# Moving the gates' exponentials, the gates and the sums of output products to later slots in a decoder trunk with gathered experts

## What was changed

ScalarE issues the exponentials of round R + 1 behind its slot k = 9 of round R and no longer behind k = 8; VectorE issues the first half of the gates of round R + 1 at k = 11 and no longer at k = 10. VectorE's sums of the attention's two output products move from slots 91 and 93 to 92 and 94, and its sum of the convolution's first output product from slot 89 to 91. The second one stays at slot 94. No operation is added, dropped or resized.

```diff
@@ ScalarE, the slot loop @@
                 weigh_slot(n)
-                if k == 8 and R + 1 < PHASES * ROUNDS:
+                if k == 9 and R + 1 < PHASES * ROUNDS:
                     peer_exp(R + 1)
@@ VectorE, beside_attention @@
-                if s in (91, 93):
-                    mix_out(1, (s - 91) // 2)
+                if s in (92, 94):
+                    mix_out(1, (s - 92) // 2)
@@ VectorE, beside_conv @@
-                if s == 89:
+                if s == 91:
                     conv_out(t, 0)
                 if s == 94:
                     conv_out(t, 1)
@@ VectorE, the slot loop @@
                     for part_ in ROUTE_AT.get(k, ()):
                         route(R + 1, part_)
-                    if k == 10:
+                    if k == 11:
                         gates(R + 1, 0)
                 if R and k == 1:
                     gates(R, 1)
```

## What the kernel has to compute

```python
def peer_ffn(hn, w_q, subkeys, u_tab, v_tab):
    ...
        q = (xc @ w_q).reshape(PEER_TOKEN_CHUNK, PEER_HEADS, 2, PEER_D_HALF)
        s = jnp.einsum('thcd,hcnd->thcn', q, subkeys, preferred_element_type=jnp.float32)
        s_top, i_top = lax.top_k(s, PEER_TOPK)
        cand = s_top[:, :, 0, :, None] + s_top[:, :, 1, None, :]
        ...
        g = jax.nn.softmax(best, axis=-1)
        u = u_tab[idx]
        act = jax.nn.gelu(jnp.einsum('td,thkd->thk', xc, u), approximate=False)
        v = v_tab[idx]
        return jnp.einsum('thk,thkd->td', (g * act).astype(v_tab.dtype), v)

def reference(...):
    ...
    for layer in range(DEPTH):
        hn = rms_norm(h, norm_mix[layer])
            ...
        h = h + mix
        h = h + peer_ffn(rms_norm(h, norm_ffn[layer]), ...)
    return rms_norm(h, norm_final)
```

## Where the time went without the edit

| | |
|---|---|
| time, median of 3 runs | 1539.68 us (1538.32 to 1680.3) |
| profiled execution: time, span | 1540.95 us, 1539.1 us |
| VectorE, TensorE, ScalarE, GpSimd busy | 71%, 67%, 40%, 39% of the span |
| moved by DMA | 610.78 MB, mean 397 GB/s |
| of it by the gathers' queue | 536.90 MB |
| chain that ended last | DMA 36%, TensorE 22%, VectorE 21%, issue 12%, ScalarE 6% |

### Its profile

One profiled execution on the slowest core, in us unless ns is written; L12 is line 12 of the kernel. 1 busy time (PEld: TensorE's weight loads), 2 busy tenths in 40 slices (PEclk: granted clock), 3 DMA queues, 4 the chain that ended last, 5 costly groups with the idle time before them and its releaser, 6 DMA issues.

```text
span 1539.1 us, 21021 instructions
## 1 busy us (share of the span) xinstructions
PE 1034.6 (67%) x6816; PEld 524.7 (34%) x6816; DVE 1088.3 (71%) x2934; ACT 616.4 (40%) x1856; POOL 607.6 (39%) x516
## 2 busy tenths in 40 slices
PE   9998866677566678676867667567678644444543
PEld 4645432333334355332344345233235301101100
DVE  5447668777426789999656779599776676666784
ACT  2423445542324435555244435355434423333321
POOL 0014435453323445443433355244444444444441
PEclk9999987668777788876987799566788755555555
DMA  9559999999999999999999999999999999999996
GB/s 396 188 195 406 411 374 420 419 389 406 420 418 416 418 418 415 420 417 397 399 416 416 399 409 419 420 417 401 395 420 399 406 419 419 420 419 420 419 420 280
DMA packets 96426, 610.78 MB, mean 397 GB/s; under 512 B 10966, under 2 KB 19414, under 8 KB 26044
## 3 DMA queue, kind: packets, MB, share of 16 engines
q0 software_dynamic: 73728, 536.90, 85.0%
q1 hardware_dynamic: 21628, 72.22, 12.1%
q10 hardware_dynamic: 960, 0.31, 0.1%
HBM read 608.34 MB, written 1.05 MB: 396 GB/s over the span
## 4 chain that ended last, share of the span: by engine, by line
DMA 36%; PE 22%; DVE 21%; issue 12%; ACT 6%; POOL 2%; SPq 0%; DVEq 0%; POOLq 0%; ACTq 0%
DMA ring<-table_dram,idx 33%; PE bank L657 8%; DVE ring L1733 8%; PE ypsum L657 6%; PE qpsum L657 5%; ACT L1137 2%; DVE arena L1616 2%; DMA arena<-heads_dram 2%; POOL ring L650 2%; PE spsum L657 1%; ACT wts L1137 1%; DVE topi L1665 1%; ACT ring L1137 1%; ACT gel L1137 1%; DMA ring<-w_in_dram 1%
## 5 line engine op out<-in xcount | busy, mean ns | idle before, releaser
L650 POOL DMA_INDIRECT ring<-table_dram,idx x512 | 607.4, 1186 | 909.4 <-PE ypsum L657 653.2
L1733 DVE CUSTOM_DVE_ANT_0 ring<-xns,ring 128x1024 f32<-128x1024 f32 x512 | 622.7, 1222 | 315.3 <-DMA ring<-table_dram,idx 302.8
L657 PE MATMUL ypsum<-ring,wts 128*32 128x256 f32 x4096 | 421.6, 505 | 450.6 <-ACT wts L1137 444.2
L1137 ACT ACTIVATE gel<-dot 128x1 f32<-128x1 f32 x512 | 103.4, 202 | 759.9 <-DVE dot L1733 737.6
L657 PEld LDWEIGHTS ypsum<-ring,wts 128*32 128x32 f32 x4096 | 99.5, 125 | 697.6 <-ACT wts L1137 635.7
L1137 ACT ACTIVATE wts<-gident,gel 128x32 f32<-128x32 f32 x512 | 164.8, 322 | 17.5
L1137 ACT ACT_TABLE_LOAD x83 | 106.5, 1283 | 5.3 <-issue 3.8
L657 PE MATMUL qpsum<-arena,hT 128*128 128x256 f32 (+1 forms) x420 | 95.5, 416 | 5.5 <-DMA arena<-heads_dram 5.1
L1616 DVE SCALAR_TENSOR_TENSOR arena<-arena,cols 128x128 f32<-128x128 f32 x300 | 88.2, 344 | 0.6
L657 PE MATMUL qpsum<-arena 128*128 128x128 f32 x372 | 84.8, 365 | 0.0
L657 PEld LDWEIGHTS qpsum<-arena,hT 128*128 128x128 f32 (+1 forms) x420 | 75.7, 198 | 24.5 <-issue 11.3
(11 more groups left out here) (196 smaller groups left out, 1023.4 us busy)
## 6 DMA issues: line engine op xcount, KB each, us to landing
arena<-heads_dram SPq DMA_DIRECT2D x34, 256.0 KB, 5.9
ring<-table_dram,idx POOLq DMA_INDIRECT x512
arena<-c_in_dram SPq DMA_DIRECT2D x4, 2048.0 KB, 24.9
arena<-heads_dram SPq DMA_DIRECT2D x7, 1152.0 KB, 25.1
arena<-heads_dram SPq DMA_DIRECT2D x7, 1024.0 KB
head<-heads_dram SPq DMA_DIRECT2D x7, 1024.0 KB
ring<-w_in_dram SPq DMA_DIRECT2D x3, 2048.0 KB, 17.6
arena<-c_out_dram SPq DMA_DIRECT2D x6, 1024.0 KB, 7.4
```

Of the source, the lines that this page charges most:

```text
L650: pool.indirect_dma_start(out=row(b), out_offset=None, in_=table[:, :], in_offset=bass.IndirectOffsetOnAxis(ap=idx[R % 2][:, k:k + 1], axi ...
L657: return nc.tensor.matmul(o_, l, r, start=start, stop=stop, **kw)
L1137: return nc.scalar.activation(out_, in_, func, **kw)
L1733: V.tensor_tensor_reduce(out=u, in0=xnr[G % 2], in1=u, scale=1.0, scalar=0.0, op0=ALU.mult, op1=ALU.add, accum_out=dot[:, k:k + 1]).then_i ...
```

## Measured

Run time stayed within half a per cent, up by 0.27%.

The changed kernel takes 1543.01 us (median of 23 runs, 1540.38 to 1546.59), the kernel before 1539.4 us (1536.23 to 1542.03 without one disturbed run). The ratio is 1.0027, 95% interval 1.0019 to 1.0034: 2.9 to 5.2 us slower, within 2%.

A forecast was written before the change was run, and what follows sets the result against it. The prediction took the gathered rows to bound the kernel. Zero for exponentials and gates and 1.8 us gained by the later sums gave 1539.7 - 1.8 = 1537.9 us, predicted as 1538 us, 8 times in 10 within 1532 to 1543 us.

The forecast's parts named there:

- The gathered rows bound the kernel: Where the change acts, page slices run at 395 to 420 GB/s once gathers fill them; VectorE waits 302.8 us for rows.
- I count zero for that part: Exponentials and gates one slot later: no effect, as VectorE waits for exponentials once, 3.3 us, and their two-slot distance stays.
- The sums two slots later let slot 90 be multiplied and weighed in the idle time: At the first convolution output product, slot 90 uses VectorE's 5.31 us idle time; TensorE goes on about 1.2 us earlier.
- The next product waits for its weights from memory, as said: After slot 90, the second half of TensorE's next output product waits for weights until 744.43, limiting the 1.2 us lead.
- The size of that gain: Later sums: 0.6 us for each of two convolution phases and the same for the attention's sums, 1.8 us in all.
- The way to the other side: Later sum before the next layer's norm, with table loads between slots 9 and 10, holds buffers 1.5 us in three stages.

## Afterwards

### Why the prediction was wrong

The main cause: the exponentials of a round, with the table load ahead of them and the one behind them, keep ScalarE from the next weights for about 3.1 us (2 x 1.28 us of loads and 0.5 us of work). Behind slot 8 most of that time was hidden, because VectorE has 2.2 us of routing between dot products 8 and 9 and these start 3.62 us apart on average; the weights of slot 9 were 0.6 us late (2.43 us after their dot product began, 1.85 us without the loads). Dot products 9 and 10 start only 2.06 us apart (1.69 us in the changed kernel). Behind slot 9 the same work therefore makes the weights of slot 10 ready 3.97 us after their dot product began, where 2.13 us were usual, and those of slot 11 3.14 in place of 2.02 us.

That this costs the time is shown by three comparisons. Moving exponentials and gates alone cost 6.1 us (1545.53 against 1539.42 us). Putting only the exponentials back in the changed kernel gave 1540.13 us (ratio 1.0000, against 1.0033 and 1544.27 us for the changed kernel beside it), so their place is worth about 4.1 us (interval of the difference of medians, from resampling the runs, 1.6 to 7.6 us). With the table loads taken out by another function the same move cost 1.0 us (1538.18 against 1537.22 us). A smaller part, about 1.9 us, goes with the later gates: with the sums moved alone the kernel took 1538.27 us, with the gates moved besides it took 1540.13 us (interval 0.2 to 2.9 us). By which path the gates cost it is open.

How the late weights reach the gathers is read from the traces, as a mean over 30 rounds. TensorE ends the row products of slots 10 and 11 5.6 and 6.6 us after the start of their dot products, where it was 4.1 and 4.8 us before, and the gathers into the buffers that this frees are issued at 6.8 and 7.8 in place of 5.5 and 5.9 us. With the exponentials put back they are issued at 5.9 and 6.6 us, and without the table loads behind slot 9 at 5.0 and 5.9 us. In which rounds the later gathers become lost time is not shown: from slot 48 to 56 of phase 1, where the first trace of the changed kernel fell to 360 GB/s and lost 1.7 us, a kernel with its weights on time fell to 330 GB/s and lost 1.9 us.

Point by point:

- "The gathered rows bound the kernel": right in the main. VectorE's longest wait is for rows, 302.8 us before and 312.2 us after. The range given for the slices, 395 to 420 GB/s, leaves out two of 374 and 389 GB/s and the last of 280.
- "I count zero for that part", the exponentials one slot later and the gates one slot later: this is the step that failed. It looked at who waits for the exponentials, VectorE once for 3.3 us, and at the distance of two slots to the gates, which stayed. Neither is what the place sets. What it sets is who waits behind the exponentials on ScalarE: the weights of the next slots. The term was 0 us and measured 6.1 us with the sums in their old slots, 4.1 us of it by the exponentials' place and about 1.9 us by the gates'.
- The sums two slots later let slot 90 be multiplied and weighed in the idle time: right, its dot product starts 5.7 us earlier. Its weights are held up by the table loads behind slot 89, for 2.5 us, and still come just in time, so TensorE adds slots 87 to 90 in one go. The next product waits for its weights from memory, as said (until 743.19 us in place of 744.43), and most of the lead is gone at slot 94 (1.3 us).
- The size of that gain, forecast 1.8 us: with the sums moved alone 1.1 us, interval a gain of 2.5 to a loss of 0.5 us. This term holds as far as the runs can tell.
- The way to the other side, 1544 us by a later sum in the dense stretch and table loads between slots 9 and 10, named the table loads but gave the later sum in the stretch ahead of the norm the first part in it and spread the loss over three stages beside the output products. That its time came near is luck in part, as the reason was only half right: the later sums cost nothing that the runs can show, and the table loads make the weights late in every round, at slots 10 and 11.
- The time: 1543.01 us against 1538 us forecast, 0.01 us outside the range of 1532 to 1543 us, on the slow side where a small gain was forecast. Gain of the sums and loss of exponentials and gates add up: 0.9993 and 1.0041 make 1.0034, and 1.0027 and 1.0033 were measured for both together.

The Trainium skill, "ScalarE: Activation LUTs", section "What ACT_TABLE_LOAD costs", gives about 1283 ns for a load and about 1380 ns more for a drain at every switch to another set, 2.66 us in all. The trace agrees on the load (1283 ns mean of 83) but shows no such drain here: the load starts 0.02 us after the weights end (611.41 to 611.43) and the exponential 0.01 us after the load ends (612.71 to 612.72). By that section of the Trainium skill two switches would keep ScalarE 5.3 us, an estimate; the measurement, 2.6 us, decides here.

### What to carry to other kernels

Work placed in a shared in-order queue is to be priced by what stands behind it there, not only by who waits for its result. A block that is longer than the beat of its neighbours, here 3.1 us with its table loads against a beat of 1.7 to 2.1 us, belongs behind the neighbour's longest step; one slot further it makes the weights of two slots of every round 1 to 2 us late, which cost this kernel about 4 us, and 6.1 us together with the later gates. Before moving two things at once, look for the one whose cost was hidden by something that does not move. And before a dip in a trace is called the effect, look for the same dip in the traces of kernels without the cause.

### What the runs showed of the hardware

A profile can be of an untypical execution: the first trace of the changed kernel is 0.4 us shorter in span than the one of the kernel before, while the medians of 23 runs lie 3.6 us apart the other way. TensorE's granted clock in the same slots of the same kernel differed between two executions, 1.00, 0.66 and 0.50 in three stretches of 4 us in one and 0.50, 0.87 and 1.00 in the other (1.00 is 2.4 GHz, 0.50 is 1.2 GHz; eight row products took 0.64 us at the one and 1.08 us at the other). In the one it fell after TensorE had idled 2.81 us; in the other it had been at 0.50 already, with TensorE busy all the time from 612 to 616 us, and was up before TensorE's next idle time of 1.45 us. The gathers' rate at one place differs between kernels whose weights are all on time: from 616 to 624 us, in two stretches of 4 us, 422 and 416 GB/s in the kernel before, 379 and 381 in the one with the exponentials put back, 330 and 360 in the one without table loads and its place behind slot 8.
